# A decoder layer's last norm: bias rows stored beforehand, scaled rows added onto them by GpSimd's DMA

## The chip, the cores and the metric

One Trainium2 chip (trn2), one core of it. The metric is device time of the whole kernel in microseconds; three runs of the kernel before are shown, and one profiled execution, whose span runs from the first to the last instruction.

## What is computed

A decoder layer for 512 tokens of width 1024: attention by two groups of heads, a norm, a mixture of 32 experts of which each token uses four, and a last norm. The change lies in the last norm alone:

```python
y = moe_ffn(h.reshape(B * S, D), w_router[l], b_router[l], w_gate[l], ...)
x = layer_norm(DEEPNORM_ALPHA * x + (1.0 + g2) * y, ln2_gain[l], ln2_bias[l])
...
def layer_norm(x, g, b):
    xf = x.astype(jnp.float32)
    mu = jnp.mean(xf, -1, keepdims=True)
    var = jnp.mean(jnp.square(xf - mu), -1, keepdims=True)
    return ((xf - mu) * lax.rsqrt(var + LN_EPS) * g + b).astype(x.dtype)
```

The output is 512 rows of 1024 float32, 2.1 MB.

## The kernel before

Each engine has a program written out by hand, and semaphores order them; nothing is scheduled by a planner in the part that matters here. In the stage of the experts, items of up to 32 tokens of one expert are worked off one after the other. For each item GpSimd gathers rows of 1 KB from HBM (`gather`, L679), TensorE multiplies them with the expert's weights (L1087 gate and up, L1097 down), which SP streams in (L464, L470), VectorE and ScalarE do the activation, VectorE weights the result (`weighted`, L1757), and GpSimd adds it onto `moe_output` in HBM with an indirect DMA that accumulates (`scatter`, L695, 128 rows of 1 KB; rows that are not used are dropped). `moe_output` begins as alpha times the residual, so that after the last scatter it holds what the last norm is to be taken of.

The tail comes after the last scatter. The tokens are four blocks q = 0 to 3 of 128 rows, a token on each partition. SP, after the last of the experts' weights, loads the norm's gain and bias, broadcast to all partitions (`row_load`, L368, into `ln2g` and `ln2b`); it then waits for all scatters (`s_sc`, scattered) and loads the four blocks into `acc` (L598, semaphores `s_al[q]`). All of SP's DMAs go through one hardware queue (q1), those of GpSimd through a software queue (q0). The norm's pieces:

- block 0 has its mean and variance from VectorE (`statistics`: two BN_STATS at L1628, BN_AGGR at L1630, plus epsilon at L1631, `s_lv`);
- blocks 1 to 3 have theirs from ScalarE: a Copy pass that sums (L1357), the negative mean (L1358), a Square pass that sums (L1362), the variance (L1363);
- ScalarE takes the root of each (`root`, L1354, `s_lr`);
- VectorE does, for each block, the reciprocal (L2036), a pass (x - mean) * gain (L2037), and a pass times reciprocal plus bias (L2038), which counts up `s_fo`;
- SP stores the block to `out` when `s_fo` allows (L601) and at the very end waits until all four are stored.

`link` on an engine makes the engine wait until that instruction has finished. These lines set VectorE's part and the stores:

```python
link(nc.vector.reciprocal(lnr[:, 1, q:q + 1], lnr[:, 0, q:q + 1]))
link(nc.vector.scalar_tensor_tensor(t, acc[:, q, :], lnmv[:, q, 0:1], ln2g, ALU.add if q else ALU.subtract, ALU.mult))
nc.vector.scalar_tensor_tensor(t, t, lnr[:, 1, q:q + 1], ln2b, ALU.mult, ALU.add).then_inc(s_fo, 1)
...
sp.wait_ge(s_fo, q + 1)
sp.dma_start(out[0, q * P:(q + 1) * P, :], ft[:, q, :]).then_inc(s_out, 16)
```

Of the kernel before, what the change touches and what calls it, by code (L numbers as in the profile page):

```python
# [8 lines left out]
T = 512  # L9
D = 1024  # L10
P = 128
QT = T // P
# [50 lines left out]
def build_layer(nc, a, out):  # L63
    f32, bf16, i32, u32 = mybir.dt.float32, mybir.dt.bfloat16, mybir.dt.int32, mybir.dt.uint32
    ALU, ACT, AX = mybir.AluOpType, mybir.ActivationFunctionType, mybir.AxisListType
    ds = bass.ds
    ctx = ExitStack()
    with ctx:
# [3 lines left out]
        def sem(name):  # L72
            return ctx.enter_context(nc.semaphore(name))
# [96 lines left out]
        rows = [att[:, n * D:(n + 1) * D] for n in (0, 1, 2, 3, 6)]  # L170
        g1r, sc2r, sh2r, ln1g, ln1b = rows[0:5]
        ln2g, ln2b = arena[:, 24, :], arena[:, 26, :]
# [8 lines left out]
        cb = cbias[:, :, :].rearrange("p a b -> p (a b)")  # L181
# [4 lines left out]
        iota4 = moe_cst[:, M_IOTA:M_IOTA + GT].unsqueeze(1).to_broadcast([P, 4, GT])  # L186
        TGk = cb[:, 365:377].bitcast(bf16).rearrange("p (q n) -> p q n", q=QT)
        ends_i = cb[:, 445:448].bitcast(i32)
        slot_tok, backv, warm = cb[:, 409:410], cb[:, 410:411], cb[:, 411:412]
        land_i, item_i = ([ms[:, 400 * v + c:400 * v + c + w].bitcast(i32) for v in range(2)] for c, w in ((0, NX + 2), (136, NXL)))  # L190
        perm_i, done_i, done7_i, base_i = ([ms[:, 400 * v + c:400 * v + c + NE].bitcast(i32) for v in range(2)] for c in (272, 304, 336, 368))
        G2 = cst[:, 256:512]
        lnst = misc[:, 768:816].rearrange("p (q n) -> p q n", q=QT)
        lnmv = misc[:, 816:824].rearrange("p (q n) -> p q n", q=QT)
        lnr = misc[:, 824:832].rearrange("p (n q) -> p n q", q=QT)
# [41 lines left out]
        acc = ringf[:, 0:4096].rearrange("p (q n) -> p q n", q=QT)  # L237
        ft = ringf[:, 4096:8192].rearrange("p (q n) -> p q n", q=QT)
# [12 lines left out]
        def loaded(name):  # L251
            if name not in loads:
                loads[name] = sem("ld_" + name)
            return loads[name]
# [47 lines left out]
        s_lv, s_lr, s_xh, s_h2, s_h2st = sem("ln_var"), sem("ln_root"), sem("xhat_ready"), sem("h2_ready"), [sem(f"h2_stored{n}") for n in range(2)]  # L302
# [19 lines left out]
        s_at, s_c, s_yb = sem("activations_transposed"), sem("down_done"), sem("y_weighted")  # L322
        s_al = [sem(f"moe_output{q}_loaded") for q in range(QT)]
        s_fo, s_out = sem("final_ready"), sem("stored")

        s_past, s_dpast = sem("pool_past_waits"), sem("dve_past_waits")

# [38 lines left out]
        def _(sp):  # L366
            def load(name, dst, src):
                sp.dma_start(dst, src).then_inc(loaded(name), 16)  # L368
            def row_load(n, src):
                dst = rows[n] if n < 5 else (ln2g, ln2b)[n - 5]  # L370
                load("rows", dst, src.to_broadcast([P, D]))
# [221 lines left out]
            sp.wait_ge(s_gu, n_items * 7)  # L593
            row_load(5, a["ln2_gain"])
            row_load(6, a["ln2_bias"])
            sp.wait_ge(s_sc, n_items * 16 + 32)
            for q in range(QT):
                sp.dma_start(acc[:, q, :], acc_rows[q * P:(q + 1) * P, :]).then_inc(s_al[q], 16)  # L598
            for q in range(QT):
                sp.wait_ge(s_fo, q + 1)  # L600
                sp.dma_start(out[0, q * P:(q + 1) * P, :], ft[:, q, :]).then_inc(s_out, 16)  # L601
            sp.wait_ge(s_out, 16 * QT)

        @block.gpsimd
        def _(pool):
# [108 lines left out]
            pool.wait_ge(s_g, n_items * 16 + 32)  # L714
            pool.wait_ge(s_sc, n_items * 16 + 32)
            pool.sem_inc(s_past, 1)

        @block.tensor
        def _(pe):
# [476 lines left out]
        def _(act):  # L1196
# [7 lines left out]
            for q in range(QT):  # L1204
                act.wait_ge(s_xT, q + 1)
                for k in range(4, KC):
                    nc.scalar.activation(hT[:, k, q * P:(q + 1) * P], XB[q][1][:, (k - 4) * P:(k - 3) * P], ACT.Identity, bias=adaT[:, k:k + 1],
                                         scale=adaT[:, 8 + k:9 + k]).then_inc(s_hTa, 1)
# [139 lines left out]
            def link(ins):  # L1348
                own[0] += 1
                ins.then_inc(chain_s["act"], 1)  # L1350
                act.wait_ge(chain_s["act"], own[0])

            def root(q, scale):
                nc.scalar.activation(lnr[:, 0, q:q + 1], lnr[:, 0, q:q + 1], ACT.Sqrt, scale=scale).then_inc(s_lr, 1)  # L1354
            for q in range(1, QT):
                act.wait_ge(s_al[q], 16)
                link(nc.scalar.activation(ft[:, q, :], acc[:, q, :], ACT.Copy, accum_out=lnst[:, q, 0:1]))  # L1357
                link(nc.scalar.activation(lnmv[:, q, 0:1], lnst[:, q, 0:1], ACT.Copy, scale=-1.0 / D))  # L1358
                if q == 1:
                    act.wait_ge(s_lv, QT + 1)  # L1360
                    root(0, 1.0)
                link(nc.scalar.activation(ft[:, q, :], acc[:, q, :], ACT.Square, bias=lnmv[:, q, 0:1], accum_out=lnst[:, q, 1:2]))  # L1362
                link(nc.scalar.activation(lnr[:, 0, q:q + 1], lnst[:, q, 1:2], ACT.Copy, scale=1.0 / D, bias=1e-5))  # L1363
                root(q, 1.0)

        @block.vector
        def _(dve):
            own = [0]

            def link(ins):  # L1370

                own[0] += 1
                ins.then_inc(chain_s["dve"], 1)
                dve.wait_ge(chain_s["dve"], own[0])
# [250 lines left out]
            def statistics(src, q):  # L1625

                for half in range(2):
                    last = nc.vector.bn_stats(lnst[:, q, half * 6:(half + 1) * 6], src[:, half * 512:(half + 1) * 512])  # L1628
                link(last)
                link(nc.vector.bn_aggr(lnmv[:, q, :], lnst[:, q, :].rearrange("p (a b) -> p a b", a=2)))  # L1630
                return nc.vector.tensor_scalar(lnr[:, 0, q:q + 1], lnmv[:, q, 1:2], 1e-5, None, ALU.add)  # L1631
# [37 lines left out]
            for q in range(QT):  # L1669
# [9 lines left out]
                t = yt[:, q % 2, :]  # L1679
# [73 lines left out]
            def weighted(b, moved, free):  # L1753

                dve.wait_ge(s_ws, moved)
                dve.wait_ge(s_sc, free)
                nc.vector.scalar_tensor_tensor(yb, bank[2 * b + 1][:, 0:256], val[:, 3, 1:2], G2, ALU.mult, ALU.mult).then_inc(s_yb, 1)  # L1757
# [268 lines left out]
            dve.wait_ge(s_c, n_items + 1)  # L2026
            weighted(1, n_items + 3, n_items * 16 + 16)

            dve.wait_ge(loaded("rows"), 112)
            for q in range(QT):  # L2030
                dve.wait_ge(s_al[q], 16)
                t = ft[:, q, :]
                if q == 0:
                    statistics(acc[:, q, :], q).then_inc(s_lv, 1)
                dve.wait_ge(s_lr, QT + q + 1)
                link(nc.vector.reciprocal(lnr[:, 1, q:q + 1], lnr[:, 0, q:q + 1]))  # L2036
                link(nc.vector.scalar_tensor_tensor(t, acc[:, q, :], lnmv[:, q, 0:1], ln2g, ALU.add if q else ALU.subtract, ALU.mult))  # L2037
                nc.vector.scalar_tensor_tensor(t, t, lnr[:, 1, q:q + 1], ln2b, ALU.mult, ALU.add).then_inc(s_fo, 1)  # L2038
        blocks.close()


# [49 lines left out]
```

## Time and profile before

| what | us |
|---|---|
| median of three runs (lowest, highest) | 1551.8 (1550.35, 1553.56) |
| span of the profiled execution | 1548.6 |
| median less span | 3.2 |
| TensorE busy | 1339.2 (86%) |
| VectorE, ScalarE, GpSimd busy | 789.7, 197.9, 279.6 |
| last scatter started, last instruction of VectorE ended | 1525.11, 1545.48 |

The profiled execution gives its span and no other time of its own, so times are set against the span, and the 3.2 us to the median are taken as what lies around it. How to read the views: the chain that ended last goes back from the last instruction to what released it, and gives start, duration and what it was. The timeline gives start, duration, engine, line, operation and tiles, with the idle time before an instruction and what ended it. PE is TensorE, DVE VectorE, ACT ScalarE, POOL GpSimd; SP issues DMAs, and a q behind an engine's name is its sequencer. The DMA view of a stretch gives, in 40 equal slices, the busy share of the 16 DMA engines in tenths (the line DMA) and what they moved (GB/s), then for each queue packets, MB and the share of the time of 16 engines, then the issues with KB each and the median time from issue to landing. The view of one line gives durations in ns as min/median/max.

### The profile page before, as it was taken

To read this page: it belongs to the slowest core of one execution; us is meant where nothing else is said; L and a number is where in the kernel's file an instruction comes from. 1 tells how busy PE (TensorE), PEld (TensorE's weight loads), DVE (VectorE), ACT (ScalarE), POOL (GpSimd) and SP (SyncE) were. 2 spreads that over 40 slices of the span, in tenths; PEclk is the share of its full clock that TensorE was granted. 3 is DMA by queue.
4 is the path that set the end of the run, shared out by engine and by line. 5 is a ranking of instruction groups with operands and counts; after the bars stand their busy time and mean duration, and the time that the engine had idled before them with its cause. 6 is when DMAs were issued, how large, how long until landed. Compare 5 with 4: busy or idle time off the path is not lost. (4 is left out here: it accounts for less than half of the span.)

```text
span 1548.6 us, 37446 instructions
## 1 busy us (share of the span) xinstructions
PE 1339.2 (86%) x13050; PEld 566.9 (37%) x13051; DVE 789.7 (51%) x2773; ACT 197.9 (13%) x522; POOL 279.6 (18%) x214
## 2 busy tenths in 40 slices
PE   7999988989969874998899899796996999799852
PEld 3444445455443321332233333232332343233311
DVE  1219694555778663454355544443553455355414
ACT  0112235554010000000000000000000000000002
POOL 0001000103521210221122212121221122122201
PEclk9999979999969986999899999997998899999976
DMA  9831074663193999979997999989899799999995
GB/s 343 235 94 62 1 235 137 243 217 150 68 374 146 406 417 418 386 296 416 406 408 303 411 409 410 389 319 413 302 405 418 291 411 408 415 397 406 412 416 220
DMA packets 124843, 488.27 MB, mean 315 GB/s; under 512 B 35955, under 2 KB 54971, under 8 KB 74620
## 3 DMA queue, kind: packets, MB, share of 16 engines
q1 hardware_dynamic: 108668, 470.84, 76.3%
q0 software_dynamic: 16128, 16.82, 5.1%
q8 instruction: 28, 0.46, 0.1%
q14 instruction: 19, 0.16, 0.0%
HBM read 474.40 MB, written 17.77 MB: 318 GB/s over the span
## 5 line engine op out<-in xcount | busy, mean ns | idle before, releaser
L1087 PE MATMUL banks<-arena,misc 128*32 128x512 f32 x5248 | 630.3, 620 | 122.3 <-DMA arena<-in_w_up 109.6
L1087 PEld LDWEIGHTS banks<-arena,misc 128*32 128x32 f32 x5248 | 168.8, 113 | 485.3 <-issue 309.5
L1097 PE MATMUL banks<-arena,master 128*32 128x256 f32 x5248 | 321.5, 386 | 2.6 <-DVE banks L1771 2.2
L1844 DVE TENSOR_SCALAR cst<-banks 128x256 f32<-128x256 f32 x82 | 34.8, 425 | 378.5 <-PE banks L1087 375.3
L1097 PEld LDWEIGHTS banks<-arena,master 128*32 128x32 f32 x5248 | 165.0, 112 | 145.5 <-issue 61.5
L679 POOL DMA_INDIRECT misc<-moe_input,misc x84 | 88.4, 1052 | 656.8 <-DVE misc L1745 626.7
L695 POOL DMA_INDIRECT moe_output<-misc x82 | 130.2, 1588 | 205.3 <-issue 199.5
L1329 ACT ACTIVATE banks<-cst 128x256 f32<-128x256 f32 x82 | 31.8, 388 | 1009.5 <-DVE cst L1844 1009.5
L847 PE MATMUL banks<-arena 128*128 128x512 f32 x256 | 112.6, 595 | 0.0
L1511 DVE CUSTOM_DVE_ANT_0 arena<-banks,master 128x128 f32<-128x128 f32 (+3 forms) x96 | 46.0, 480 | 59.3 <-PE banks L947 55.8
L1716 DVE SCALAR_TENSOR_TENSOR master<-banks,cbias 128x512 bf16<-128x512 f32 x85 | 63.8, 750 | 13.1 <-issue 4.1
L847 PEld LDWEIGHTS banks<-arena 128*128 128x128 f32 x256 | 47.9, 190 | 60.5 <-issue 59.4
L1294 ACT ACTIVATE arena<-arena,misc 128x128 f32<-128x128 f32 (+3 forms) x96 | 53.1, 554 | 63.8 <-DVE misc L1511 63.8
L1764 DVE LOAD_MASK_SELECT banks<-master x84 | 1.2, 14 | 115.8 <-DMA master<-expert_bias 101.8
L1764 DVE STREAM_SHUFFLE banks<-master 128x512 f32<-128x512 f32 x84 | 58.3, 694 | 0.7
L902 PE MATMUL banks<-arena 128*128 128x512 f32 x128 | 56.0, 594 | 0.0
L1712 DVE STREAM_TRANSPOSE master<-cst 128x256 f32<-128x256 f32 x82 | 53.5, 652 | 4.4 <-PE banks L1097 1.6
L1706 DVE STREAM_TRANSPOSE misc<-misc 128x256 f32<-128x256 f32 x83 | 53.4, 644 | 4.0 <-DMA misc<-moe_input,misc 3.9
L957 PE MATMUL banks<-cst,arena 128*128 128x128 f32 x240 | 39.3, 298 | 10.9 <-ACT arena L1302 10.4
L947 PE MATMUL banks<-arena 64*128 64x128 f32 (+3 forms) x192 | 43.5, 533 | 3.8 <-DVE misc L1511 3.6
L957 PEld LDWEIGHTS banks<-cst,arena 128*128 128x128 f32 x240 | 27.6, 149 | 33.9 <-issue 23.5
L1855 DVE SCALAR_TENSOR_TENSOR cst<-banks,cst 128x256 f32<-128x256 f32 x82 | 34.8, 425 | 9.1
(376 smaller groups left out, 1119.6 us busy)
## 6 DMA issues: line engine op xcount, KB each, us to landing
arena<-in_w_gate SPq DMA_DIRECT2D x128, 1024.0 KB, 15.4
arena<-in_w_up SPq DMA_DIRECT2D x128, 1024.0 KB, 17.6
arena<-in_w_down SPq DMA_DIRECT2D x128, 1024.0 KB, 17.6
arena<-in_w_ada SPq DMA_DIRECT2D x12, 2048.0 KB, 12.9
arena<-in_w_in SPq DMA_DIRECT2D x2, 2048.0 KB, 10.7
master<-bias_by_distance SPq DMA_DIRECT2D x16, 256.0 KB, 4.4
arena<-in_w_in SPq DMA_DIRECT2D x8, 256.0 KB, 4.4
arena<-in_cmp_k_w SPq DMA_DIRECT2D x2, 1024.0 KB, 6.1
```

The costliest lines, as they stand in the source:

```text
L679: pool.indirect_dma_start(xg, None, h2_d, bass.IndirectOffsetOnAxis(ap=idx_g, axis=0), bounds_check=4 * T - 1, oob_is_err=False).then_inc( ...
L695: pool.indirect_dma_start(acc_d, bass.IndirectOffsetOnAxis(ap=idx_s, axis=0), yb, None, bounds_check=4 * T - 1, oob_is_err=False, compute_ ...
L847: last = nc.tensor.matmul(b[:, :], w_in[:, k, where:where + P], hT[:, k, :], start=(k == 0), stop=(k == KC - 1))
L902: last = nc.tensor.matmul(YB[q][n][:, :], mixT[:, k, q * P:(q + 1) * P], w_out[:, k, n * 512:(n + 1) * 512], start=(k == 0), stop=(k == KC ...
L957: last = nc.tensor.transpose(bank[3 + half][:, kb * P:(kb + 1) * P], Sb[:, s % 4, half, kb * P:(kb + 1) * P], ident)
L1087: last = nc.tensor.matmul(two(bank[2 * b][strip(j), :]), hTe[:, k, :], pair[:, :, k % 2, quarter(j)], start=False, stop=(k == KC - 1), ski ...
L1097: last = nc.tensor.matmul(bank[2 * b + 1][strip(j), 0:256], actT[:, q, c, :], DN(b, q, c)[:, quarter(j)], start=False, stop=(q == 3 and c ...
L1294: nc.scalar.activation(Sb[:, s % 4, u % 2, 0:n], Sb[:, s % 4, u % 2, 0:n], ACT.Exp, scale=-1.0, bias=umin[:, u:u + 1], accum_out=usum[:, u ...
L1706: nc.vector.transpose(hTe, xg.rearrange("p (t k) -> p k t", k=KC)).then_inc(s_xe, 1)
L1712: nc.vector.transpose(actT, gcl.rearrange("p (t q c) -> p q c t", q=4, c=2)).then_inc(s_at, 1)
L1716: return nc.vector.scalar_tensor_tensor(OH, iota7.unsqueeze(1).to_broadcast([P, QT, P]), backv, posr[:, :, e].to_broadcast([P, QT, P]), AL ...
L1764: nc.vector.stream_shuffle(bank[2 * b][:, :], brow[:, b, 0:512], [1] * GT).then_inc(s_gb, 1)
```

## The change

The output is made in two pieces. SP stores the bias row to all 512 rows of `out` as soon as `ln2_bias` is loaded. The norm then leaves out its bias, and GpSimd adds each finished block onto `out` with an indirect DMA that accumulates, 128 rows of 4 KB each; the row numbers are made by VectorE from a table that lies in SBUF (token number in two parts). GpSimd waits for the four stores first. VectorE takes the statistics of blocks 0 and 1, ScalarE those of 2 and 3, and the blocks are loaded in the order 0, 2, 1, 3. VectorE keeps the pass (x - mean) * gain, and the multiplication with the reciprocal root becomes a pass of ScalarE (Copy with a scale for each row).

```diff
+        row_o, idx_o = cb[:, 200:204], cb[:, 204:208].bitcast(u32)
...
+            sp.wait_ge(loaded("rows"), 112)
+            for q in range(QT):
+                sp.dma_start(out[0, q * P:(q + 1) * P, :], ln2b).then_inc(s_ob, 16)
             sp.wait_ge(s_sc, n_items * 16 + 32)
-            for q in range(QT):
+            for q in (0, 2, 1, 3):
                 sp.dma_start(acc[:, q, :], acc_rows[q * P:(q + 1) * P, :]).then_inc(s_al[q], 16)
-            for q in range(QT):
-                sp.wait_ge(s_fo, q + 1)
-                sp.dma_start(out[0, q * P:(q + 1) * P, :], ft[:, q, :]).then_inc(s_out, 16)
+            sp.wait_ge(s_ob, 16 * QT)
             sp.wait_ge(s_out, 16 * QT)
...
+            pool.wait_ge(s_oi, 1)
+            pool.wait_ge(s_ob, 16 * QT)
+            for q in range(QT):
+                pool.wait_ge(s_fo, q + 1)
+                pool.indirect_dma_start(out[0], bass.IndirectOffsetOnAxis(ap=idx_o[:, q:q + 1], axis=0), ft[:, q, :], None,
+                                        bounds_check=T - 1, oob_is_err=False, compute_op=ALU.add).then_inc(s_out, 16)
+            pool.wait_ge(s_out, 16 * QT)
...
-            for q in range(1, QT):
+            for q in (2, 3):
                 act.wait_ge(s_al[q], 16)
                 link(nc.scalar.activation(ft[:, q, :], acc[:, q, :], ACT.Copy, accum_out=lnst[:, q, 0:1]))
-                link(nc.scalar.activation(lnmv[:, q, 0:1], lnst[:, q, 0:1], ACT.Copy, scale=-1.0 / D))
-                if q == 1:
-                    act.wait_ge(s_lv, QT + 1)
-                    root(0, 1.0)
+                nc.scalar.activation(lnmv[:, q, 0:1], lnst[:, q, 0:1], ACT.Copy, scale=-1.0 / D).then_inc(s_lm, 1)
+                act.wait_ge(s_lm, q - 1)
                 link(nc.scalar.activation(ft[:, q, :], acc[:, q, :], ACT.Square, bias=lnmv[:, q, 0:1], accum_out=lnst[:, q, 1:2]))
                 link(nc.scalar.activation(lnr[:, 0, q:q + 1], lnst[:, q, 1:2], ACT.Copy, scale=1.0 / D, bias=1e-5))
+                if q == 2:
+                    for q2 in (0, 1):
+                        act.wait_ge(s_lv, QT + q2 + 1)
+                        root(q2, 1.0)
                 root(q, 1.0)
+            for q in range(QT):
+                act.wait_ge(s_fg, q + 1)
+                act.wait_ge(s_rc, q + 1)
+                nc.scalar.activation(ft[:, q, :], ft[:, q, :], ACT.Copy, scale=lnr[:, 1, q:q + 1]).then_inc(s_fo, 1)
...
+            link(nc.vector.tensor_tensor(row_o, TGk[:, :, 0], TGk[:, :, 1], ALU.add))
+            nc.vector.tensor_copy(idx_o, row_o).then_inc(s_oi, 1)
             dve.wait_ge(loaded("rows"), 112)
+            for q in (0, 1):
+                dve.wait_ge(s_al[q], 16)
+                statistics(acc[:, q, :], q).then_inc(s_lv, 1)
             for q in range(QT):
-                dve.wait_ge(s_al[q], 16)
-                t = ft[:, q, :]
-                if q == 0:
-                    statistics(acc[:, q, :], q).then_inc(s_lv, 1)
+                if q > 1:
+                    dve.wait_ge(s_lm, q - 1)
+                    dve.wait_ge(s_lr, QT + q + 1)
+                nc.vector.scalar_tensor_tensor(ft[:, q, :], acc[:, q, :], lnmv[:, q, 0:1], ln2g, ALU.add if q > 1 else ALU.subtract,
+                                               ALU.mult).then_inc(s_fg, 1)
                 dve.wait_ge(s_lr, QT + q + 1)
-                link(nc.vector.reciprocal(lnr[:, 1, q:q + 1], lnr[:, 0, q:q + 1]))
-                link(nc.vector.scalar_tensor_tensor(t, acc[:, q, :], lnmv[:, q, 0:1], ln2g, ALU.add if q else ALU.subtract, ALU.mult))
-                nc.vector.scalar_tensor_tensor(t, t, lnr[:, 1, q:q + 1], ln2b, ALU.mult, ALU.add).then_inc(s_fo, 1)
+                nc.vector.reciprocal(lnr[:, 1, q:q + 1], lnr[:, 0, q:q + 1]).then_inc(s_rc, 1)
```

How the instructions now stand, at three places of the tail (lines of the changed kernel where it is the changed one; names in brackets are the semaphores waited for).

ScalarE, its last instructions, before: blocks 1, 2 and the beginning of 3 (moe_output1_loaded is the load of block 1, ln_var VectorE's variance, own_act a link).

```order
L1357 ACTIVATE arena,misc<-arena 128x1024 [waits moe_output1_loaded]
L1358 ACTIVATE misc<-misc 128x1 [waits own_act]
L1354 ACTIVATE misc<-misc 128x1 [waits ln_var,own_act]
L1362 ACTIVATE arena,misc<-arena,misc 128x1024
L1363 ACTIVATE misc<-misc 128x1 [waits own_act]
L1354 ACTIVATE misc<-misc 128x1 [waits own_act]
L1357 ACTIVATE arena,misc<-arena 128x1024 [waits moe_output2_loaded]
L1358 ACTIVATE misc<-misc 128x1 [waits own_act]
L1362 ACTIVATE arena,misc<-arena,misc 128x1024 [waits own_act]
L1363 ACTIVATE misc<-misc 128x1 [waits own_act]
L1354 ACTIVATE misc<-misc 128x1 [waits own_act]
```

ScalarE, the end of its program now, from the mean of block 2 on; L1364 is the root, L1370 the Square pass, L1380 the new scaling pass.

```order
L1368 ACTIVATE misc<-misc 128x1 [waits own_act]
L1370 ACTIVATE arena,misc<-arena,misc 128x1024 [waits final_mean_ready]
L1371 ACTIVATE misc<-misc 128x1 [waits own_act]
L1364 ACTIVATE misc<-misc 128x1 [waits ln_var,own_act]
L1364 ACTIVATE misc<-misc 128x1 [waits ln_var]
L1364 ACTIVATE misc<-misc 128x1
L1367 ACTIVATE arena,misc<-arena 128x1024 [waits moe_output3_loaded]
L1368 ACTIVATE misc<-misc 128x1 [waits own_act]
L1370 ACTIVATE arena,misc<-arena,misc 128x1024 [waits final_mean_ready]
L1371 ACTIVATE misc<-misc 128x1 [waits own_act]
L1364 ACTIVATE misc<-misc 128x1 [waits own_act]
L1380 ACTIVATE arena<-arena,misc 128x1024 [waits final_inverse_root_ready,final_gained] x4
```

Block 1's two passes are gone from the head of this program, the roots of blocks 0 and 1 stand between block 2's variance and block 2's own root, ahead of all of block 3, and the four scaling passes stand behind block 3.

VectorE before, blocks 0 and 1 behind the statistics (ln_root is ScalarE's root).

```order
L2036 RECIPROCAL misc<-misc 128x1 [waits ln_root]
L2037 SCALAR_TENSOR_TENSOR arena<-arena,misc 128x1024 [waits own_dve]
L2038 SCALAR_TENSOR_TENSOR arena<-arena,misc 128x1024 [waits own_dve]
L2036 RECIPROCAL misc<-misc 128x1 [waits ln_root,moe_output1_loaded]
L2037 SCALAR_TENSOR_TENSOR arena<-arena,misc 128x1024 [waits own_dve]
L2038 SCALAR_TENSOR_TENSOR arena<-arena,misc 128x1024 [waits own_dve]
```

VectorE now, from the statistics of block 1 on; L2055 is the pass with the gain, L2058 the reciprocal.

```order
L1644 BN_STATS misc<-arena 128x6 [waits moe_output1_loaded]
L1644 BN_STATS misc<-arena 128x6
L1646 BN_AGGR misc<-misc 128x2 [waits own_dve]
L1647 TENSOR_SCALAR misc<-misc 128x1 [waits own_dve]
L2055 SCALAR_TENSOR_TENSOR arena<-arena,misc 128x1024
L2058 RECIPROCAL misc<-misc 128x1 [waits ln_root]
L2055 SCALAR_TENSOR_TENSOR arena<-arena,misc 128x1024
L2058 RECIPROCAL misc<-misc 128x1 [waits ln_root]
L2055 SCALAR_TENSOR_TENSOR arena<-arena,misc 128x1024 [waits ln_root,final_mean_ready]
L2058 RECIPROCAL misc<-misc 128x1 [waits ln_root]
```

Each block has one pass of 1024 in place of two, and all of them stand behind block 1's statistics, the load of which is now the third of four.

SP now, from the loads of the norm's gain and bias to its end (ld_rows is the landing of these, scattered the last scatter's); L600 is the store of the bias rows.

```order
L370 DMA arena<-in_ln_gain 128x1024 [waits gate_up_slot_used]
L370 DMA arena<-in_ln_bias 128x1024
L600 DMA out<-arena 128x1024 [waits ld_rows]
L600 DMA out<-arena 128x1024 x3
L601 ISA
L603 DMA arena<-moe_output 128x1024 [waits scattered]
L603 DMA arena<-moe_output 128x1024 x3
L2059 UNCONDITIONAL_BRANCH [waits stored,bias_rows_stored]
```

The four stores of bias rows stand between the load of the bias and the wait for the last scatter, in the same queue as the loads of the blocks at L603, and the stores of finished blocks are gone.

GpSimd now, the last scatter (L698) and its end (final_ready is `s_fo`, counted up by ScalarE).

```order
L696 ISA [waits y_weighted]
L698 DMA moe_output<-misc 2048x256 [waits scattered]
L717 REGISTER_ALU
L724 DMA out<-arena,cbias 512x1024 [waits gathered,scattered,final_ready,bias_rows_stored,output_row_numbers_ready]
L724 DMA out<-arena,cbias 512x1024 [waits final_ready] x3
L2059 UNCONDITIONAL_BRANCH [waits stored]
```

The four indirect DMAs at L724 are new here; before, GpSimd's program ended with the wait for its scatters.

## Rows read from the trace of the kernel before

**Rows 1.** The chain that ended last, in order of time: start us, us, what
```profile
1525.11 3.07 DMA moe_output<-misc
...
1528.58 4.28 DMA arena<-moe_output
...
1532.88 1.16 ACT arena L1357 x2
...
1544.20 1.28 DVE arena L2038
```

**Rows 2.** Timeline, last 50 us: start us, us, engine line operation tiles [idle before <-releaser]
```profile
1499.00 2.50 SPq L368 DMA_DIRECT2D arena<-in_ln_bias  x1
...
1525.11 1.57 POOL L695 DMA_INDIRECT moe_output<-misc  x1 [4.45 <-DVE misc L1757]
1528.19 1.77 SPq L598 DMA_DIRECT2D arena<-moe_output  x4
1531.64 1.29 DVE L1628 BATCH_NORM_STATS2 misc<-arena 128x6 f32<-128x512 f32 x2 [7.49 <-DMA arena<-moe_output]
...
1533.20 0.15 DVE L1631 TENSOR_SCALAR misc<-misc 128x1 f32<-128x1 f32 x1
...
1536.01 1.04 ACT L1357 ACTIVATE arena<-arena 128x1024 f32<-128x1024 f32 x1
...
1537.37 8.48 SPq L601 DMA_DIRECT2D out<-arena  x4
1537.41 1.15 ACT L1362 ACTIVATE arena<-arena,misc 128x1024 f32<-128x1024 f32 x1
1537.45 1.28 DVE L2037 SCALAR_TENSOR_TENSOR arena<-arena,misc 128x1024 f32<-128x1024 f32 x1
...
1538.68 0.20 ACT L1363 ACTIVATE misc<-misc 128x1 f32<-128x1 f32 x1
...
1538.92 0.20 ACT L1354 ACTIVATE misc<-misc 128x1 f32<-128x1 f32 x1
```

**Rows 3.** DMA view of 1545.4 to 1548.6, the last store: 40 slices, queue, issues
```profile
DMA  0000000000029999998999899986000000000000
...
q1 hardware_dynamic: 144, 0.52, 40.4%
...
out<-arena SPq DMA_DIRECT2D x1, 512.0 KB, 2.7
```

**Rows 4.** DMA view of 1490 to 1522, issues: KB each, us to landing
```profile
arena<-in_ln_bias SPq DMA_DIRECT2D x1, 512.0 KB, 24.0
```

**Rows 5.** DMA view of 1523 to 1528, the last scatter: 40 slices, queue
```profile
DMA  1000000000000000000000000000000000521100
...
q0 software_dynamic: 147, 0.01, 3.2%
```

**Rows 6.** View of one line, L679, the gathers
```profile
L679 POOL DMA_INDIRECT misc<-moe_input,misc x84: 1022/1049/1262, 452.3 to 1515.6; - x84
...
DMA to landing us min/median/max: 2.7/6.0/6.9
```

**Rows 7.** View of one line, L598, the four loads of the summed rows
```profile
DMA to landing us min/median/max: 3.3/4.9/6.4
```

**Rows 8.** View of one line, L695, the scatters: duration ns min/median/max
```profile
L695 POOL DMA_INDIRECT moe_output<-misc x82: 1567/1587/1619, 485.9 to 1525.1; - x82
```

**Rows 9.** DMA view of 1218 to 1223, a scatter with the DMA engines else empty
```profile
DMA  0110000000000000000009999979741000000000
GB/s 33 66 66 0 0 0 0 0 0 0 0 0 0 0 0 0 0 0 0 0 0 82 49 123 139 156 115 180 107 66 25 8 0 0 0 0 0 0 0 0
DMA packets 155, 0.15 MB, mean 30 GB/s; under 512 B 22, under 2 KB 150, under 8 KB 155
...
q0 software_dynamic: 153, 0.15, 23.0%
```

**Rows 10.** Timeline of 1216 to 1224, GpSimd's row
```profile
1218.52 1.59 POOL L695 DMA_INDIRECT moe_output<-misc  x1 [2.45 <-issue]
```

More of the change, by code:

```diff
@@ L324, in build_layer @@
         s_fo, s_out = sem("final_ready"), sem("stored")
+        s_lm, s_ob, s_oi, s_fg, s_rc = sem("final_mean_ready"), sem("bias_rows_stored"), sem("output_row_numbers_ready"), sem("final_gained"), sem("final_inverse_root_ready")
         s_past, s_dpast = sem("pool_past_waits"), sem("dve_past_waits")
```

## The prediction

> **What bounds the kernel now.** I read the chain that ended last first, from the last scatter on. The last scatter of expert results lands 3.07 us after GpSimd starts it at 1525.11; the four loads of the summed rows follow, then ScalarE's first pass of block 1, and from there VectorE alternates L2037 and L2038 until 1545.48 [rows 1]. Nothing else runs in this tail, so each microsecond gained or lost in it is one of the span. The timeline of the same stretch gives the prices [rows 2]: a VectorE pass over 128x1024 is 1.28 us, a ScalarE pass 1.04 (L1357) or 1.13 to 1.15 (L1362); VectorE's statistics of block 0 take from 1531.64 to 1533.35, 1.71 us; a block on ScalarE needs 2.67 us from the start of L1357 to the start of L1363 (1536.01 to 1538.68) and 0.24 more to its root. The four output stores are issued as each block is ready (SP's row starts at 1537.37 and covers four issues), so three of them lie beside VectorE's work, and only the last, issued at 1545.5, is seen: 2.7 us to landing [rows 3], 1548.2, and 0.4 more to the end of the span at 1548.6. The sum below is made against that span; the median of the runs is 1551.8, 3.2 us longer, and I carry the difference over.
>
> **The change, part by part.** *Two small VectorE instructions* (row numbers). They stand behind the last weighting, while the last scatter is under way: VectorE is idle there until 1531.64 [rows 2]. Nothing; if that cover were gone, some 0.3 us.
>
> *Bias rows stored beforehand.* SP issues them as soon as ln2_bias has landed. That load is issued at 1499.00 [rows 2] and lands 24.0 us later [rows 4], since the last expert's weights are ahead of it: at 1523.0, long after one would think. So the four stores do not lie in some quiet earlier time; they start 2 us ahead of the last scatter. One store keeps the 16 DMA engines busy for 40.4% of 3.2 us, 1.29 us, beginning some 0.8 us after its issue [rows 3], so four fill them from 1523.8 to 1529.0. Today this stretch is empty: 3.2% [rows 5]. The last scatter's packets, which fall at about 1527.3 to 1527.8 [rows 5], come to lie among the stores' packets. How much later does it then land? Below: nothing (0). Above: a gather, with as many rows, lands in 2.7 us at best and in 6.0 at the median, when weights stream beside it [rows 6]: 3.3 us. But the stores are done at 1529.0, and what is left then goes as fast as today, with landing some 0.4 us behind: so about 1529.4 in place of 1528.2. I take 1.2 us. SP's wait for the scatter, its four loads behind that, and everything after them shift by it. The stores themselves are issued by about 1525, before that wait would have ended, so SP loses nothing.
>
> *The loads in the order 0, 2, 1, 3.* Today they land 3.3 to 6.4 us after issue [rows 7], at 1531.5, 1532.9, about 1534.5 and 1535.9; shifted, block 0 is there at 1532.7, block 2 at 1534.1, block 1 at 1535.7 and block 3 at 1537.1. Same cost.
>
> *Passes split between VectorE and ScalarE.* VectorE does statistics for blocks 0 (done 1534.5) and 1 (1535.8 to 1537.5), ScalarE those of 2 and 3. ScalarE's block 2 starts at 1534.1, its variance is there at 1537.0, and then root 1 is queued ahead of root 2 and of all of block 3, and waits for VectorE's block 1 until 1537.5: this wait, 0.5 us, is new. Block 3 starts at 1537.8, its variance instruction at 1540.5, its root at 1540.7. Only behind that come ScalarE's four new scaling passes. At 1.1 us each (between the two forms above) they end at 1541.9, 1543.0, 1544.1 and 1545.2. VectorE's four gain passes (1.28 plus a reciprocal each) run from 1537.5 to 1543.4 and are each ready ahead of the scaling. So four passes of 1.28 us leave VectorE's chain, and four of 1.1 come onto ScalarE's: the last block is ready at 1545.2 against 1545.48. Without the 1.2 us above it would have been 1544.0. This part alone is a gain of 1.5 us, and the late scatter eats most of it.
>
> *GpSimd's accumulating DMAs in place of SP's stores.* Here the cost lies. Each is 128 rows of 4 KB, added onto HBM. GpSimd's instruction takes 1.59 us for a scatter of 128 rows [rows 8]; the first can start at 1541.9, the others at 1543.5, 1545.1, 1546.7. The first data flow 2.1 us after the instruction starts: the scatter at 1218.52 reaches full share in the slice at 1220.6 [rows 9, 10]. So data start at 1544.0. What a 4 KB row costs when it is accumulated, no row shows. A plain one costs 1.29 us x 16 / 128 = 0.161 us of one DMA engine [rows 3]; that is the floor. A 1 KB row that is accumulated, with the DMA engines otherwise empty, costs 23.0% x 5 us x 16 / 128 = 0.144 us [rows 9], against a quarter of 0.161 for 1 KB of a plain store: 3.6 times as much for a byte. By bytes a 4 KB row would cost 0.575; that is the ceiling. Each of 16 engines has 32 rows in the four DMAs: 5.2 us at the floor, 18.4 at the ceiling. In between: an addition has to bring in two operands, the source and the old output, and twice the plain price is 10.3 us; the fastest slice of the lone scatter moved 180 GB/s [rows 9], at which 2.10 MB take 11.7. I take 11.0, nearer to the rows of the same 4 KB length, as the 1 KB figure holds each engine's slow start once in 8 KB. Then GpSimd's instructions are hidden, the DMA engines have a backlog until the end: 1544.0 + 11.0 + 0.5 to land + 0.4 = 1555.9. Today's four stores were hidden but for one; these are hidden for hardly more than 1 us.
>
> The Trainium skill (DMA: Bandwidth & Descriptors, section "Anatomy of one DMA") has a fit for DMAs that GpSimd issues, 2.0 us plus the bytes at 436 GB/s; an estimate by it is 3.2 us for one of these, the last landing 3.2 us after GpSimd's last issue at 1546.7 and the span ending at 1550.3. The lone scatter of this trace does not agree: its data came at 180 GB/s at best [rows 9].
>
> Sum: 1555.9 - 1548.6 = +7.3 us (stores +7.6, the scatter's delay included in when they start; VectorE's part -0.3). 1551.8 + 7.3 = **1559.1 us**.
>
> **Rivals.** *(a) Accumulation of 4 KB rows costs as much as a plain store (22%).* For it: most of the 0.144 us may be a fixed price of a row, which 4 KB rows pay a quarter as often. Against: the 3.6 above. Then GpSimd's issuing decides: the last instruction at 1546.7, data at 1548.8, 1.3 of data, 0.9 behind: 1551.0, +2.4 us, or +1.2 if the scatter is not delayed: 1553.0 to 1554.2, not slower by what can be told. (This is also where the fit of the Trainium skill, DMA: Bandwidth & Descriptors, "Anatomy of one DMA", comes out.) It decides from 0.21 us a row: below it the 32 rows end within 6.8 us, and the end lies less than 3.1 us later than now.
>
> *(b) The byte price holds, 0.575 us a row (12%).* Rows are worked off in short pieces, each with the read of the old value behind it. 1544.0 + 18.4 + 0.9 = 1563.3, +14.7: 1566.5.
>
> *(c) GpSimd prepares four pieces for a row (5%).* Its instruction would take 4 x 1.59 = 6.4 us; four from 1541.9 end at 1567.3; with 1.6 behind, 1568.9, +20.3: 1572. Only the 1 KB rows of the trace are known to be taken whole.
>
> *(d) Faster (3%).* Needs the scatter undelayed, plain-priced rows and an instruction as short as the gather's 1.05 us [rows 6]: last block at 1544.0, data at 1546.1, 1.3 of data, 0.9 behind: 1548.3, -0.3 us, still no difference that can be measured. So more than this must be wrong for a real gain.
>
> **How the numbers follow.** About 0.2%, 3.1 us, is what a measurement of this kernel can tell from no change. My forecast (58%) is the twice-priced row, its own range +5 to +10 us, 1557 to 1562. Slower: 58 + 12 + 5 = 75%; same: (a) 22%; faster: 3%. The range goes from 1553.5, inside (a) and above its undelayed end, to 1565, halfway into (b): out of it are (c), (d), half of (b) and some 5% of (a), under 20% in all.
>
> **What would show it.** In the profile after: four stores from SP issued at about 1523; the last scatter landing near 1529.4; ScalarE idle for some 0.5 us ahead of root 1; the scaling pass x4 on ScalarE from about 1540.8; four GpSimd instructions of 1.6 us from 1541.9; then GpSimd's DMA queue alone for some 11 us at 16 engines, about 0.34 us a row, and no other engine at work after 1548. It is wrong if the last DMA lands within 4 us of GpSimd's last instruction (then a), if that instruction is far longer than 1.6 us (c), or if the scatter lands at 1528.2 as now.

## The result and the profile after

| | before | after |
|---|---|---|
| median of the runs, us | 1551.49 (4 runs, 1550.35 to 1553.56) | 1564.1 (4 runs, 1563.04 to 1564.17) |
| ratio to before, 95% interval | | 1.008 (1.0066 to 1.0095) |
| span of the profiled execution, us | 1548.6 | 1561.0 |
| last scatter's start to the end of the span ("tail"), us | 23.5 | 37.0 |

Slower by 12.6 us, 0.8%; 1559.1 had been forecast, with a range from 1553.5 to 1565. The span grew by 12.4 us. In the profile after, the stage of the experts ended 1.1 us earlier (the last scatter starts at 1524.05, not at 1525.11 as in [rows 1]), so the tail grew by more than the span: 37.0 - 23.5 = 13.5 us. All that follows is told in the tail, from the start of the last scatter, as the span ahead of it differs by some us from run to run. Each tail is read from one profiled execution.

The timeline after, SP's, ScalarE's and GpSimd's rows of the tail (they answer to [rows 2]):

```profile
1521.92 2.88 SPq L600 DMA_DIRECT2D out<-arena  x4
...
1524.05 1.57 POOL L698 DMA_INDIRECT moe_output<-misc  x1 [4.42 <-DVE misc L1773]
1528.89 1.77 SPq L603 DMA_DIRECT2D arena<-moe_output  x4
...
1537.57 0.30 ACT L1364 ACTIVATE misc<-misc 128x1 f32<-128x1 f32 x2 [0.29 <-DVE misc L1647]
...
1540.79 4.25 ACT L1380 ACTIVATE arena<-arena,misc 128x1024 f32<-128x1024 f32 x4
...
1542.87 1.55 POOL L724 DMA_INDIRECT out<-arena,cbias  x1 [17.26 <-ACT arena L1380]
...
1548.44 1.55 POOL L724 DMA_INDIRECT out<-arena,cbias  x1 [0.30 <-issue]
```

From its chain of waits (the answer to [rows 1]):

```profile
1524.05 4.83 DMA moe_output<-misc
...
1529.77 6.03 DMA arena<-moe_output
1535.80 0.02 issue
1535.82 1.30 DVE misc L1644 x2
```

The bias rows go out at 1521.92, 2.1 us ahead of the last scatter, and SP's wait for it ends 4.83 us after the scatter's start, where it was 3.07. The chain then goes by block 1, the third load, and VectorE's statistics of it, for which ScalarE waits 0.29 us ahead of the second root. The four scaling passes end at 1545.04, 21.0 us into the tail; before, the last block was ready at 20.4. The first accumulating DMA starts at 1542.87, 0.9 us after its block was ready (1541.93), and the four follow each other every 1.86 us.

The DMA view of 1536 to 1562 after (40 slices of 0.65 us; it answers to the single store in [rows 3]), and then the view of GpSimd's four DMAs at L724:

```profile
DMA  0000000000000937999989999999998000000000
GB/s 38 0 0 0 0 0 0 0 0 0 0 0 0 82 38 126 183 214 214 183 170 221 202 183 202 208 208 189 208 208 176 13 0 0 13 0 0 0 0 0
...
q0 software_dynamic: 576, 2.10, 45.4%
```

```profile
L724 POOL DMA_INDIRECT out<-arena,cbias x4: 1552/1553/1553, 1542.9 to 1548.4; - x4
...
DMA to landing us min/median/max: 6.5/7.7/9.0
```

The DMA engines are full from about 1545 to 1556 and move some 200 GB/s. 45.4% of 16 engines over 26 us is 189 us, 0.369 us for each of the 512 rows, against 0.161 for a plain one. The last DMA lands 9.0 us after its issue, at 1557.4. And then the span does not end. The view of L2059 shows why; this line closes the program of every engine, and each has a DRAIN there:

```profile
L2059 POOLq DRAIN  x1: 3219/3219/3219, 1557.6 to 1557.6; - x1
```

GpSimd's end of program takes 3.2 us, and it now stands behind the last landing: 1557.6 to 1560.8, and all engines end at 1561.0. In the kernel before the same instruction lay beside the norm's loads:

```profile
L2039 POOLq DRAIN  x1: 2890/2890/2890, 1528.3 to 1528.3; - x1
```

### The profile page after: what moved, and what is told of

Its sections match the earlier page's. It is cut to its first block and busy times, and to the rows that moved or that the text cites. A ratio compares the mean times of both kernels' runs of the same rounds, so it can differ in the third digit from the quotient of the medians.

```text
span 1561.0 us, 37460 instructions
## 1 busy us (share of the span) xinstructions
PE 1341.7 (86%) x13050; PEld 567.9 (36%) x13051; DVE 784.6 (50%) x2775; ACT 199.4 (13%) x520; POOL 285.9 (18%) x218
## 5 line engine op out<-in xcount | busy, mean ns | idle before, releaser
L698 POOL DMA_INDIRECT moe_output<-misc x82 | 130.2, 1587 | 205.0 <-issue 199.2
## 6 DMA issues: line engine op xcount, KB each, us to landing
arena<-in_w_gate SPq DMA_DIRECT2D x128, 1024.0 KB, 13.8
```

Source lines behind the costliest of these rows:

```text
L698: pool.indirect_dma_start(acc_d, bass.IndirectOffsetOnAxis(ap=idx_s, axis=0), yb, None, bounds_check=4 * T - 1, oob_is_err=False, compute_ ...
```

## The experiments

The tail in each is the span less the start of the last scatter. Ratios are to the kernel before, over the runs shared with it.

| kernel | tail, us | median, us | before, us | ratio (95%) |
|---|---|---|---|---|
| rows overwritten, not added | 30.5 | 1555.98 | 1550.1 | 1.0045 (1.0029 to 1.006) |
| kernel before, GpSimd ends last | 26.6 | 1552.67 | 1550.11 | 1.0019 (1.0011 to 1.0028) |
| GpSimd without its last wait | 35.1 | 1562.66 | 1550.1 | 1.008 (1.0066 to 1.0093) |
| bias rows behind the loads | 37.0 | 1562.25 | 1550.1 | 1.0082 (1.0066 to 1.0099) |
| bias rows early | 34.7 | 1561.46 | 1549.54 | 1.007 (1.0053 to 1.0088) |
| split of passes alone | 22.8 | 1549.77 | 1550.1 | 0.9999 (0.9989 to 1.001) |
| kernel before, gain first | 23.0 | 1549.19 | 1550.11 | 0.9999 (0.9991 to 1.0008) |
| the same, last block halved | 22.8 | 1550.5 | 1550.11 | 1.0002 (0.9994 to 1.0011) |

### What the addition costs: rows overwritten, not added

```diff
-                                        bounds_check=T - 1, oob_is_err=False, compute_op=ALU.add).then_inc(s_out, 16)
+                                        bounds_check=T - 1, oob_is_err=False).then_inc(s_out, 16)
```

> The changed kernel with the addition left out: the indirect DMAs overwrite the bias rows, so that the output lacks the bias. Theory A (an accumulated 4 KB row costs 0.33 us of a DMA engine, a plain one 0.16, and the four DMAs are bound by the engines): GpSimd's DMA queue has half the engine time, the last data follow GpSimd's last instruction (start at +18.9 us from the first scatter-free start, 1548.4) by 3.4 us, landing at about 1552.2 in place of 1557.4: 5 us less, about 1559. Rival C (GpSimd's preparing, 1.55 us and a gap of 0.3 for each, is the bound): no change within 1 us.

The DMA view of 1536 to 1555 and the line L724 of this kernel:

```profile
DMA  0000000000000000069969969979930000000000
...
q0 software_dynamic: 576, 2.10, 27.7%
```

```profile
L724 POOL DMA_INDIRECT out<-arena,cbias x4: 975/990/1024, 1542.7 to 1546.6; - x4
...
DMA to landing us min/median/max: 3.4/3.7/4.0
```

27.7% of 16 engines over 19 us is 84 us, 0.164 us a row: the plain price. The tail is 30.5 us, 6.5 less than with the addition, more than the 5 expected, since GpSimd's instruction is also shorter (0.99 against 1.55 us): the last DMA starts 1.5 us earlier in the tail, and lands 4.0 us after its start, not 9.0. The difference in engine time, (189 - 84) / 16 = 6.6 us, comes to nearly the same, in part by chance, as the plain rows do not keep the DMA engines full. Rival C is out: GpSimd's preparing bounds the plain rows (the busy share of the DMA engines has gaps), not the added ones.

### What GpSimd's end costs: the kernel before, with GpSimd ending last

```diff
             pool.wait_ge(s_sc, n_items * 16 + 32)
             pool.sem_inc(s_past, 1)
+            pool.wait_ge(s_out, 16 * QT)
```

> The kernel before with one wait added: GpSimd waits for SP's four stores (stored, 64) before it ends. No transfer and no pass is changed. Theory A (whatever it waited for, GpSimd's end of program costs some 3 us after its last wait; 2.9 us in the kernel before, hidden beside the norm, 3.2 us in the changed kernel): GpSimd's end comes after the last landing and the tail from the last scatter's start to the end grows from 23.5 to 26.7 us, +3.2 us, about 0.2%. Rival B2 (the end was long because GpSimd's own accumulating DMAs had only just been done): GpSimd's end takes below 0.5 us and the tail stays at 23.5 us.

The view of the line that closes its programs, SP's and GpSimd's rows:

```profile
L2040 SPq DRAIN  x1: 7/7/7, 1547.6 to 1547.6; - x1
L2040 POOLq DRAIN  x1: 2890/2890/2890, 1547.6 to 1547.6; - x1
```

No transfer and no pass was changed, and the tail grew by 3.1 us; the ratio, 1.0019 (1.0011 to 1.0028), is clear of 1. (2.9 us of it is the drain; 0.2 lies ahead, as the load of block 1 landed 8.0 us into the tail, after 7.8 before.) SP's drain takes 7 ns at the same moment, GpSimd's 2.89 us, 20 us after its own last DMA had landed. Theory A holds: it is a price of GpSimd's end, and it lengthens the span when nothing lies beside it.

### Whether that end can be hidden: GpSimd without its last wait

```diff
-            pool.wait_ge(s_out, 16 * QT)
```

> The changed kernel, but GpSimd doesn't wait for its own four accumulating DMAs at the end; SP still does. In the changed kernel GpSimd's end of program (its DRAIN, 3.2 us, 1557.6 to 1560.8) follows that wait and stands between the last landing and the end. Theory A (the drain is a fixed price of GpSimd's end, exposed because GpSimd is now last): the drain starts at about 1550 and lies beside the data, the end comes 0.4 us after the last landing, 3.3 us earlier: about 1561. Rival B (the drain lasts until GpSimd's DMAs are done): the drain grows to some 7 us and ends with or behind the data, and the gain is between 0 and 3 us.

```profile
L2058 POOLq DRAIN  x1: 13790/13790/13790, 1546.8 to 1546.8; - x1
```

```profile
L724 POOL DMA_INDIRECT out<-arena,cbias x4: 1552/1553/1553, 1544.0 to 1549.6; - x4
...
DMA to landing us min/median/max: 6.2/7.5/8.5
```

Theory A as put here fell. The drain begins at 1546.8, before the last of the four DMA instructions starts (1549.6), but it lasts 13.8 us, to 1560.6, 2.5 us past the last landing (1549.6 + 8.5 = 1558.1). So beginning early did not let it end before GpSimd's DMAs had landed, and some 2.5 us stayed behind them: rival B. The tail is 35.1 us, 1.9 less, within the 0 to 3 of that rival; 0.9 of it is the shorter end (2.5 in place of 3.4 us from the last landing to GpSimd's end), the other 1.0 an earlier last landing (32.4 us into the tail, 33.4 in the change), which this edit does not explain: half of it is the third load, there 0.5 us sooner, half the additions. Two tails can thus differ by some 1 us for no reason of the edit. The ratio is that of the change, 1.008.

### What the bias rows cost, first try: stored behind the loads

```diff
-            sp.wait_ge(loaded("rows"), 112)
-            for q in range(QT):
-                sp.dma_start(out[0, q * P:(q + 1) * P, :], ln2b).then_inc(s_ob, 16)
...
                 sp.dma_start(acc[:, q, :], acc_rows[q * P:(q + 1) * P, :]).then_inc(s_al[q], 16)
+            sp.wait_ge(loaded("rows"), 112)
+            for q in range(QT):
+                sp.dma_start(out[0, q * P:(q + 1) * P, :], ln2b).then_inc(s_ob, 16)
```

> The changed kernel with the four stores of bias rows issued behind the loads of the four blocks, on the same queue. Theory A (the stores beside the last scatter delay it by 1.8 us, and the loads begin 0.6 us more slowly behind them): the scatter lands 3.1 us after its start again, the first load 3.4 us after its issue, the first GpSimd DMA starts 1.5 to 2.4 us earlier, and so does the end: about 1562. Rival D (the delay has another cause, such as the run): the scatter still takes 4.8 us, no change. A third way: the stores, now beside the loads, hold these up, or their landing (some 1.5 us after the last load) holds GpSimd up; then below 1 us.

From its chain of waits and its timeline:

```profile
1525.93 3.08 DMA moe_output<-misc
```

```profile
1530.84 2.24 SPq L603 DMA_DIRECT2D out<-arena  x4
...
1538.39 0.30 ACT L1364 ACTIVATE misc<-misc 128x1 f32<-128x1 f32 x2 [1.00 <-DVE misc L1647]
...
1544.45 1.55 POOL L724 DMA_INDIRECT out<-arena,cbias  x1 [16.95 <-ACT arena L1380]
```

The view of L723, GpSimd's wait ahead of its first addition, here and in the change:

```profile
L723 POOLq EVENT_SEMAPHORE  x1: 784/784/784, 1542.8 to 1542.8; - x1
```

```profile
L723 POOLq EVENT_SEMAPHORE  x1: 42/42/42, 1542.0 to 1542.0; - x1
```

The scatter is back at 3.08 us, so it was the stores that held it up. But the tail stayed at 37.0 us, the third way. The stores now lie beside the loads (block 1 comes late, ScalarE waits 1.00 us for it in place of 0.29). Still, the first scaled block is ready 16.8 us into the tail, 1.1 earlier than in the change; then GpSimd waits 0.78 us more, for the last of the four stores, which lands at 1543.55. So its first DMA starts 18.5 us into the tail, after 18.8. The last addition landed at the same place, as the last DMA took 0.3 us longer to land (9.3 us); why is open.

### Second try: the bias rows stored far earlier

```diff
             masters_after(2)
+            for q in range(QT):
+                sp.dma_start(out[0, q * P:(q + 1) * P, :], a["ln2_bias"].to_broadcast([P, D])).then_inc(s_ob, 16)
...
-            sp.wait_ge(loaded("rows"), 112)
-            for q in range(QT):
-                sp.dma_start(out[0, q * P:(q + 1) * P, :], ln2b).then_inc(s_ob, 16)
```

> The changed kernel with the bias rows stored far earlier, from HBM to HBM (ln2_bias broadcast to the 512 rows of the output, four DMAs on SP's queue during the attention stage), so that neither the last scatter nor GpSimd's first accumulating DMA can meet them. Theory A (the stores cost 1.8 us by the scatter they delay and some 0.3 by slower loads, and the accumulated rows and GpSimd's end keep their price): the last scatter lands 3.1 us after its start, GpSimd's first accumulating DMA starts at about +16.8 in place of +18.8 us, the tail is about 35.0 in place of 37.0 us; the time is still about 0.7% over the kernel before. Rival D2 (the additions cannot go faster, whatever stands before them, as when the stores were put behind the loads and the tail stayed at 37.0): tail 36.5 to 37.

From its chain, its timeline, and the DMA view of 1543 to 1560:

```profile
1527.12 3.04 DMA moe_output<-misc
```

```profile
1541.58 4.25 ACT L1379 ACTIVATE arena<-arena,misc 128x1024 f32<-128x1024 f32 x4
1543.65 1.55 POOL L723 DMA_INDIRECT out<-arena,cbias  x1 [14.96 <-ACT arena L1379]
```

```profile
q0 software_dynamic: 576, 2.10, 69.5%
```

The stores were issued at 287.6 to 289.5 us, in a stretch of attention. GpSimd's first addition starts 16.5 us into the tail, the tail is 34.7 us, 2.3 less: theory A. The additions kept their price (69.5% of 16 engines over 17 us is 189 us again). The time is still 0.7% over the kernel before, so where the bias rows are stored is not the reason that the change loses.

### The split of passes alone

The bias rows and GpSimd's DMAs are taken out, SP stores the scaled blocks as in the kernel before.

```diff
-            sp.wait_ge(s_ob, 16 * QT)
+            for q in range(QT):
+                sp.wait_ge(s_fo, q + 1)
+                sp.dma_start(out[0, q * P:(q + 1) * P, :], ft[:, q, :]).then_inc(s_out, 16)
             sp.wait_ge(s_out, 16 * QT)
```

> The changed split of passes between VectorE and ScalarE alone: no bias rows, no accumulating DMAs, SP stores the scaled blocks through its own queue as before; the output lacks the bias. Theory A: the split by itself gains, the last block is ready 16.2 us after the last scatter landed at most (in the kernel before 17.3), and the last store needs 2.7 us: 1.5 to 2 us faster than the kernel before, about 1550. Rival E (the split itself loses, by ScalarE's longer chain): slower than the kernel before by 0 to 2 us.

```profile
1540.36 4.25 ACT L1372 ACTIVATE arena<-arena,misc 128x1024 f32<-128x1024 f32 x4
1541.52 3.46 SPq L603 DMA_DIRECT2D out<-arena  x4
```

```profile
DMA to landing us min/median/max: 2.7/3.1/3.4
```

The last block is ready at 1544.6, 18.95 us into the tail, 1.4 earlier than before, close to the prediction's 1.5 for this part. Of that only 0.65 arrives at the end: the blocks now come every 1.04 us, faster than the 1.29 us in which the DMA engines store one, so the last store queues and lands after 3.4 us, not 2.7. The timing can't tell it from no change. Neither way named beforehand held: it does not lose, and it gains less than the 1.5 to 2 us.

### Two tries at a faster tail

```diff
                 if q == 0:
                     statistics(acc[:, q, :], q).then_inc(s_lv, 1)
+                    gained()
                 dve.wait_ge(s_lr, QT + q + 1)
                 link(nc.vector.reciprocal(lnr[:, 1, q:q + 1], lnr[:, 0, q:q + 1]))
-                link(nc.vector.scalar_tensor_tensor(t, acc[:, q, :], lnmv[:, q, 0:1], ln2g, ALU.add if q else ALU.subtract, ALU.mult))
+                if q:
+                    gained()
```

(`gained` is the pass that is taken out below it.)

> The kernel before with the pass (x - mean) * gain of block 0 put ahead of the wait for ScalarE's root, where VectorE idles for 1.2 us. Theory: VectorE's eight passes start 1.2 us earlier, the last block is ready 19.2 us after the last scatter's start in place of 20.4, and the tail is 22.3 us in place of 23.5: -1.2 us, below what the timing can tell (0.2%), seen in the trace. Rival: VectorE then waits for the roots of blocks 1 to 3, since ScalarE sets the pace: less than 0.5 us.

```profile
1536.71 0.16 DVE L2039 RECIPROCAL misc<-misc 128x1 f32<-128x1 f32 x1 [0.21 <-ACT misc L1354]
...
1539.73 0.16 DVE L2039 RECIPROCAL misc<-misc 128x1 f32<-128x1 f32 x1 [0.21 <-ACT misc L1354]
```

The rival holds: VectorE starts earlier and then waits for the roots of blocks 2 and 3, since ScalarE needs some 3.0 us for a block's statistics. Tail 23.0, 0.4 us gained.

```diff
-                nc.vector.scalar_tensor_tensor(t, t, lnr[:, 1, q:q + 1], ln2b, ALU.mult, ALU.add).then_inc(s_fo, 1)
+                for h in parts_of(q):
+                    nc.vector.scalar_tensor_tensor(t[:, h], t[:, h], lnr[:, 1, q:q + 1], ln2b[:, h], ALU.mult, ALU.add).then_inc(s_fo, 1)
```

(`parts_of` gives two halves of the columns for the last block; SP stores each.)

> As e7, and the last block's last pass is made in two halves of 512 columns, each stored at once. Theory: half of the last store is under way while VectorE does the second half, and the second store has half the bytes: 0.6 us less behind the last pass, tail 21.7 us, -1.8 us against the kernel before. Rival: a fifth issue on SP (0.35 us) and the fixed part of a store's landing (2.7 us, of which 1.3 are data) eat it: -1.2 as e7.

Tail 22.8, another 0.2 us. Neither can be told from the kernel before in time, so no version here is shown to beat it.

## Why the prediction was right in direction and short by 5 us

The 13.55 us by which the tail grew (23.45 to 37.0, unrounded) come apart as follows. *Split of passes*: -0.65 (split alone against before). *Bias rows*: +2.3 (the change against bias rows early). *Addition*: +6.5 (the change against rows overwritten). *GpSimd's end*: +3.1 (GpSimd ending last). The rest, 2.3 us, is worked out as what is left and was not taken away by itself, so that the terms add up by construction. The traces show where it lies, between a block's readiness and its data: 0.9 us until GpSimd's instruction starts and 2.1 more until the first data, where SP's store had data 0.8 us after its issue [rows 3]. Each term is a difference of two tails, and good to some 1 us; the split's -0.65 is within that.

Set against the sum's own tail, 1555.9 - 1525.11 = 30.8 us, the 37.0 are 6.2 us more: 1.1 because the first block was ready late (17.9 us into the tail, 16.8 forecast), 0.9 until GpSimd started, 0.9 by the additions (12.4 us from first data to landing, 11.5 forecast), and 3.2 by the end. The median missed by 5.0 only, as the stage of the experts ended 1.1 us earlier, by chance. By the steps of the prediction:

- *The price of an added row.* Taken between 0.161 and 0.575 us, with twice the plain price as the middle and 0.344 in the sum: measured 0.369, or 11.8 us of all 16 engines (189 / 16), not 11.0. In the trace's packets a typical added row takes 0.328 us, twice the plain 0.160; the first on each engine takes 0.65 to 1.8 us. Rival (a), a plain price, is out, as it held up to 0.21 us; so is (b), 0.575. The time lies above the likeliest case's own range of 1557 to 1562, but not by (b)'s mechanism: that it lies inside the whole range, which reached to 1565 for half of (b), is partly luck.
- *The scatter beside the stores.* The place and the cause were right: 4.83 us to landing, back to 3.1 in both kernels that move the stores. The size was 1.8, with 1.2 taken. Block 1's load, the third, was there 11.75 us into the tail, 10.6 forecast: 0.6 of that is the scatter, the rest mostly that it took 6.0 us from issue to landing, where the third load before took 5.6. Why it did is not settled; in the kernel without GpSimd's last wait, with the same stores ahead, it was 0.5 us quicker.
- *Root 1's wait on ScalarE*: 0.29 us against 0.5. *The last block's readiness*: 21.0 us into the tail against 20.1 forecast, from the late scatter and the late third load.
- *GpSimd's start.* The forecast let its instruction start the moment a block is ready; it started 0.9 us later. Its length, 1.55 us, was right, and (c) is out. The 0.3 us between its instructions changed nothing, as the DMA engines had a backlog.
- *The end.* This is the step that failed: the 0.4 in "0.5 to land + 0.4". It came from a kernel in which SP ends last; measured, 3.6 us lie between the last landing and the end of the span. With GpSimd ending last, its drain of 3.2 us comes out from under the norm. "Nothing else runs in this tail" was not so: the kernel before had the drain in its trace at 1528.3, and the sum did not ask what the engine that the change puts last still does after its last wait.

One reading beside the Trainium skill. The fit of its page DMA: Bandwidth & Descriptors ("Anatomy of one DMA") gives an estimate of 3.2 us for one of these DMAs; the overwritten rows took 3.4 to 4.0 us from issue to landing, close to it, the added ones 6.5 to 9.0. So it served for the copy and not for the addition.

## What to carry to other kernels

A transfer that also adds took the DMA engines 2.2 times as long here as a plain one (0.369 against 0.164 us a row), and it is paid in full where it ends the kernel: the split of passes, which alone had the last block ready 1.4 us sooner, does not buy that. Before a last step moves to another engine, look at what that engine does between its last wait and the end of the program; a price that was hidden becomes part of the span. And "beforehand" is only as early as the data allow: a store that waits for a load at the back of a full queue ended up here beside the very transfer that the tail begins with, and put behind it, it held up the additions instead.

## What had not been expected of the hardware

GpSimd's drain at the end took 2.89 us with none of its DMAs open (20 us after the last, too), 3.22 us just behind its four additions (and just behind four copies), and 13.8 us when it began before the last addition had been started, ending 2.5 us after that one had landed. The same indirect DMA took GpSimd 0.99 us to prepare when it copied 128 rows of 4 KB and 1.55 us when it added them; a gather and a scatter of 1 KB rows took 1.05 and 1.59 us [rows 6, 8], so the length of a row hardly counts there.
